# u with q1 and q2 with q0 multiplied in 256 columns, scores of a head pair issued alternately, small transfers moved back

## The edit

u and q1 (and q2 and q0) lie in two neighbouring banks of PSUM, group by group side by side (`out_at`), and one matmul of 256 columns reads 128 columns of one block's chunk and 128 of the other's, through an access pattern that spans two ring slots (`own_half`). Squares, Gelu and scaling read their 128 columns of each group from there (`own_groups`, `own_heads`). VectorE makes the head scales of q2 and q0 together. The bias, residual and averaging inputs are issued behind chunk 21 instead of before chunk 11. The scores of heads 2p and 2p+1, which use the rows 0 to 63 and 64 to 127 of the array, are issued alternately (`score_pair`).

```diff
@@ -65,7 +65,7 @@
 GRAINS = 4 * len(SPLIT_BLOCKS)
 
 
-BANKS = {"v1": (0, 1, 2, 3), "u0": (6,), "q1": (7,), "q2": (0,), "q0": (1,), "k0": (6, 7), "k1": (0, 1, 2, 3), "gv0": (6, 7),
+BANKS = {"v1": (0, 1, 2, 3), "u0": (6,), "q1": (6,), "q2": (0,), "q0": (0,), "k0": (6, 7), "k1": (0, 1, 2, 3), "gv0": (6, 7),
          "k2": (0, 1, 2, 3), "v0": (6, 7), "v2": (0, 1, 2, 3)}
 
 
@@ -385,14 +385,26 @@
             b, kind, g, a = TILES[t]
             return BANKS[f"{kind}{g}"][a]
 
-        def before_in_bank(t):
-            return max((x for x in range(t) if bank_of(x) == bank_of(t)), default=None)
-
-        def free_after(t):
-
-            if t in KQ_TILES:
-                return kq_scaled, KQ_TILES.index(t) + 1
-            return act_evac, ACT_TILES.index(t) + 1
+        def own_tile(t):
+            return TILES[t][1] in "qu"
+
+        def banks_of(t):
+            return (bank_of(t), bank_of(t) + 1) if own_tile(t) else (bank_of(t),)
+
+        def free_before(t):
+
+            old = [x for x in range(t) if set(banks_of(x)) & set(banks_of(t)) and not (own_tile(t) and own_tile(x) and x > t - 2)]
+            ends = ((kq_scaled, KQ_TILES), (act_evac, ACT_TILES))
+            return [(s, max(z.index(x) for x in old if x in z) + 1) for s, z in ends if any(x in z for x in old)]
+
+        def own_groups(t):
+
+            z = ps[:, bank_of(t), 0:1]
+            return bass.AP(z.tensor, z.offset + P * ((t - T_U) % 2), [z.ap[0], [2 * P, GROUPS], [1, P]])
+
+        def own_heads(t):
+            z = ps[:, bank_of(t), 0:1]
+            return bass.AP(z.tensor, z.offset + P * ((t - T_U) % 2), [z.ap[0], [2 * P, GROUPS], [HEAD, 2], [1, HEAD]])
 
 
 
@@ -512,13 +524,15 @@
             load(rows[:], rows_d, gmlp_loaded)
             load(sguw[0:Q], sguw_d, gmlp_loaded)
             load(wmask[0:Q], wmask_d, gmlp_loaded)
+            for c in range(RING, 2 * RING):
+                chunk(c)
             for j in range(COLS):
                 sp.dma_start(s_bias[j * G:(j + 1) * G, :], vecs_d[0:Q, V_SBIAS + j].rearrange("(r t) -> t r", r=GROUPS),
                              allow_slow_non_contiguous=True).then_inc(bias_loaded, 16)
             for j in range(COLS):
                 load(xres[j * G:(j + 1) * G], xres_d.rearrange("(r t) (j c) -> t j r c", r=GROUPS, j=COLS)[:, j], xres_loaded)
             load(mats[:], mats_d[:, 1:3, :], mats_loaded)
-            for c in range(RING, N_CHUNKS):
+            for c in range(2 * RING, N_CHUNKS):
                 chunk(c)
             for n in range(2):
                 sp.wait_ge(y_done, n + 1)
@@ -669,7 +683,11 @@
                     act.wait_ge(kq_summed, i - 1)
                 else:
                     act.wait_ge(sq_added, KD)
-                act.activation(sq[:, i % 2, 0:n], ps[:, bank_of(t), 0:n], ACT.Square).then_inc(kq_squared, 1)
+                if own_tile(t):
+                    act.activation(sq[:, i % 2, 0:n].rearrange("p (r n) -> p r n", r=GROUPS), own_groups(t), ACT.Square)\
+                        .then_inc(kq_squared, 1)
+                else:
+                    act.activation(sq[:, i % 2, 0:n], ps[:, bank_of(t), 0:n], ACT.Square).then_inc(kq_squared, 1)
 
             def evacuate(t):
 
@@ -679,7 +697,7 @@
                 act.wait_ge(rstd_ready, 1)
                 if kind == "u":
                     for r in range(GROUPS):
-                        ins = act.activation(u[:, r * P:(r + 1) * P], ps[:, bank_of(t), r * P:(r + 1) * P], ACT.Gelu,
+                        ins = act.activation(u[:, r * P:(r + 1) * P], own_groups(t)[:, r, :], ACT.Gelu,
                                              scale=rstd[:, col + r:col + r + 1])
                     ins.then_inc(act_evac, 1)
                 elif kind == "v":
@@ -954,7 +972,8 @@
                 for t in tiles_in(b):
                     a = TILES[t][3]
                     if n % 4 == 0:
-                        pe.wait_ge(*free_after(before_in_bank(t)))
+                        for z in free_before(t):
+                            pe.wait_ge(*z)
                     for e in range(2):
                         k = 2 * (n % 4) + e
                         ws = slice(e * W, (e + 1) * W)
@@ -968,19 +987,20 @@
             def own_half(t, half):
 
                 c = 2 * TILES[t][0] + half
-                if half == 0 and before_in_bank(t) is not None:
-                    pe.wait_ge(*free_after(before_in_bank(t)))
+                if half == 0:
+                    for z in free_before(t):
+                        pe.wait_ge(*z)
                 pe.wait_ge(*raw_ready(c))
-                w = raw(c).rearrange("p (k j n) -> p k j n", k=4, j=COLS)
+                pe.wait_ge(*raw_ready(c + 2))
+                one, other = raw(c), raw(c + 2)
                 for k in range(4):
                     for r in range(GROUPS):
                         kk = 4 * half + k
-                        ins = quads(bank_of(t), P * r, P, xq, kk, r, lambda j: w[:, k, j, :], kk == 0 and r == 0, kk == KD - 1)
-                ins.then_inc(proj_done if half else chunk_done, 1)
-
-            def own_block(kind, g):
-                for half in range(2):
-                    own_half(tiles_in(block_of(kind, g))[0], half)
+                        bank, at = out_at((bank_of(t), bank_of(t) + 1), r)
+                        ins = quads(bank, at, 2 * P, xq, kk, r, lambda j: bass.AP(
+                            one.tensor, one.offset + k * W + P * j, [one.ap[0], [other.offset - one.offset, 2], [1, P]]),
+                            kk == 0 and r != 1, kk == KD - 1)
+                ins.then_inc(proj_done if half else chunk_done, 2)
 
             def turn_kq(i):
                 n = width_of(TILES[KQ_TILES[i]][1])
@@ -1000,19 +1020,21 @@
                                         one, start=True, stop=True)
                 ins.then_inc(stat_ready, 1)
 
-            def scores(hd):
-                p, r0 = hd // 2, HEAD * (hd % 2)
-                hr = slice(r0, r0 + HEAD)
-                bank = SCORE[hd % 2]
-                if hd >= 2:
-                    pe.wait_ge(softmax_in, hd - 1)
-                pe.matmul(ps[:, bank, 0:N0], qT[hr, 0, p, :], kT0[hr, p, :], start=True, stop=True)
+            def score_pair(p):
+
+                if p >= 1:
+                    pe.wait_ge(softmax_in, 2 * p)
+                rows_of_head = [slice(HEAD * e, HEAD * e + HEAD) for e in range(2)]
+                for e, hr in enumerate(rows_of_head):
+                    pe.matmul(ps[:, SCORE[e], 0:N0], qT[hr, 0, p, :], kT0[hr, p, :], start=True, stop=True)
                 for g, kT in ((1, kT1), (2, kT2)):
                     for r in range(CLASSES):
                         sl = slice(SLOT * r, SLOT * r + SLOT)
-                        ins = pe.matmul(ps[sl, bank, N0 + (g - 1) * P:N0 + g * P], qT[hr, g, p, sl],
-                                        kT[hr, p, r * P:(r + 1) * P], start=True, stop=True)
-                ins.then_inc(scores_done, 1)
+                        for e, hr in enumerate(rows_of_head):
+                            ins = pe.matmul(ps[sl, SCORE[e], N0 + (g - 1) * P:N0 + g * P], qT[hr, g, p, sl],
+                                            kT[hr, p, r * P:(r + 1) * P], start=True, stop=True)
+                            if (g, r) == (2, CLASSES - 1):
+                                ins.then_inc(scores_done, 1)
 
             def weigh(hd):
                 hc = slice(HEAD * hd, HEAD * hd + HEAD)
@@ -1062,9 +1084,8 @@
             own_half(T_U, 0)
             row_norms()
             own_half(T_U, 1)
-            own_block("q", 1)
-            own_block("q", 2)
-            own_block("q", 0)
+            own_half(T_U + 2, 0)
+            own_half(T_U + 2, 1)
             pe.wait_ge(ident_loaded, 16)
             grain(4)
             turn_kq(0)
@@ -1146,8 +1167,7 @@
 
 
             pe.wait_ge(tr_used, len(KQ_TILES))
-            scores(0)
-            scores(1)
+            score_pair(0)
             pe.wait_ge(act_evac, len(ACT_TILES))
             pe.wait_ge(cat_ready, 1)
             for hd in range(HEADS):
@@ -1160,8 +1180,8 @@
                     if i == 1:
                         ins.then_inc(chunk_done, 1)
                 turn_probs(hd)
-                if hd + 2 < HEADS:
-                    scores(hd + 2)
+                if hd % 2 == 0 and hd + 2 < HEADS:
+                    score_pair(hd // 2 + 1)
                 if hd == HEADS - 1:
                     turn(TR_B, b_nat[:, 0:2 * P], P, (b_ready, 1))
                 if hd >= 1:
@@ -1437,12 +1457,17 @@
             def head_scales(i, n):
 
                 _, kind, g, a = TILES[KQ_TILES[i]]
-                n, m = (GROUPS, 2) if kind == "q" else (n, HEADS)
-                col = S_Q if kind == "q" else S_G0 if g == 0 else 0
-                sums = st_m[:, 0:n * m].rearrange("p (n h) -> p n h", n=n)
                 v.wait_ge(kq_summed, i + 1)
-                link(v.scalar_tensor_tensor(out=sums, in0=sums, scalar=1 / HEAD, in1=eps_sq[:, col:col + n].unsqueeze(2)
```

(35 more changed lines are left out.)

## The computation

```python
def mixer_ab(h, w_in, sgu_g, sgu_b, sgu_w, sgu_bias, q_g, k_g, w_out):
    proj = h @ w_in                         # (512, 1024) @ (1024, 1024 + 9 * 512)
    a = gelu(proj[..., :1024])
    u, v = a[..., :512], a[..., 512:]
    a_out = chunked_spatial_gating(u, layer_norm(v, sgu_g, sgu_b), sgu_w, sgu_bias)
    qkv = proj[..., 1024:].reshape(bn, s, 3, 3, 8, 64)
    for g in range(3):                      # windows 128, 512, 2048; rates 1, 4, 16
        q = apply_rope(rms_norm(qkv[:, :, 0, g], q_g[g]), pos)
        k = apply_rope(rms_norm(qkv[:, :, 1, g], k_g[g]), pos)
        o, l = dilated_group_attention(q, k, qkv[:, :, 2, g], rate, n_back)
    ...                                     # merge of the groups by softmax of l
    return concatenate([a_out, b_out], -1) @ w_out

# layer 0: x += mixer_ab(rms_norm(x)); x += swiglu(rms_norm(x))
# layer 1: x += mixer_cd(rms_norm(x)); x += swiglu(rms_norm(x))
```

## Where the time went without the edit

| what | before |
|---|---|
| time, median of 3 (lowest to highest) | 443.98 us (442.98 to 445.76) |
| profiled execution, its own time / span of its slowest core | 444.62 / 442.8 us |
| spans of cores 0 to 7 | 422.4, 431.7, 442.8, 442.6, 442.6, 441.7, 421.7, 430.7 us |
| their mean granted clock | 0.979, 0.96, 0.912, 0.916, 0.909, 0.911, 0.979, 0.964 |
| core 2: TensorE / VectorE / ScalarE busy | 417.4 (94%) / 126.4 (29%) / 102.4 us (23%) |
| core 2: matmuls of u, q1, q2, q0 (768 of 128 columns) | start 34.8 us, end 73.2 us, 24.9 us of work |
| core 2: the same stage, small matmuls of the row norms inside it | 3.0 us |
| core 2: grains 4 and 5 with the first transpose of q | 73.2 to 79.3 us |
| core 2: VectorE from the sums of q1 to its scaled tile (L1434 to L1453) | 59.83 to 63.05 us |
| core 2: GpSimd's rotation of q1 (L569 to L573) | 63.22 to 65.16 us |
| core 2: DMA share 34 to 88 us, bytes moved | 0.93 to 1.00, about 320 GB/s |

### Profiler output for the unedited kernel

How to read it: one execution, slowest core, us unless ns; L and a number is a source line. 1 busy time by engine, 2 the same in 40 slices (tenths; PEclk the granted TensorE clock), 3 DMA queues, 4 the chain that set the end, 5 groups by cost and what they waited for, 6 DMA issues and landing times.

```text
span 442.8 us, 10463 instructions; the slowest of 8 cores (421.7 to 442.8 us)
## 1 busy us (share of the span) xinstructions
PE 417.4 (94%) x4741; PEld 290.7 (66%) x4741; DVE 126.4 (29%) x302; ACT 102.4 (23%) x187; POOL 62.3 (14%) x90
## 2 busy tenths in 40 slices
PE   6899667999999999999998999999999969999997
PEld 6799566899799799767554556755546656433432
DVE  2751046551972760113110000010011493210000
ACT  3740331523612441534102010100010212001100
POOL 1100011440184081000000000000000491000000
PEclk9699889999999999999988888888888886999999
DMA  7999999993344439895999999999996999999940
GB/s 159 306 328 326 258 320 330 342 340 118 96 107 135 138 98 259 264 289 167 269 270 303 334 343 333 345 333 342 341 319 200 289 323 310 297 321 345 338 142 24
DMA packets 20908, 116.22 MB, mean 262 GB/s; under 512 B 3264, under 2 KB 4512, under 8 KB 9216
## 3 DMA queue, kind: packets, MB, share of 16 engines
q1 hardware_dynamic: 20720, 115.30, 82.1%
q10 hardware_dynamic: 144, 0.26, 0.2%
HBM read 115.29 MB, written 0.26 MB: 261 GB/s over the span
## 4 chain that ended last, share of the span: by engine, by line
PE 89%; DVE 3%; issue 3%; DMA 2%; POOL 1%; ACT 1%; SPq 0%; DVEq 0%; POOLq 0%; ACTq 0%
PE ps L1053 36%; PE ps L1265 15%; PE ps L872 10%; PE ps L874 9%; PE ps L873 9%; PE ps L883 4%; DMA ring<-w_all 2%; DVE c_acc L1674 1%; PE ps L1009 1%; PE ps L1013 1%; PE ps L1022 1%; POOL taps_pool L602 1%; DVE c_acc L1669 1%; PE ps L1317 1%; PE ps L1027 1%
## 5 line engine op out<-in xcount | busy, mean ns | idle before, releaser
L872 PE MATMUL ps<-w_hi,xg 128*128 128x512 f32 (+1 forms) x172 | 71.3, 414 | 3.1 <-DVE w_lo L1475 3.1
L874 PE MATMUL ps<-w_lo,xg 128*128 128x512 f32 (+1 forms) x172 | 69.1, 402 | 0.0
L873 PE MATMUL ps<-w_hi,xg 128*128 128x512 f32 (+1 forms) x172 | 69.1, 402 | 0.0
L1053 PE MATMUL ps<-ring,xT_g 128*32 128x256 f32 (+2 forms) x944 | 54.3, 386 | 3.6 <-ACT sil L792 1.9
L872 PEld LDWEIGHTS ps<-w_hi,xg 128*128 128x128 f32 (+1 forms) x172 | 46.8, 272 | 6.5 <-issue 3.8
L873 PEld LDWEIGHTS ps<-w_hi,xg 128*128 128x128 f32 (+1 forms) x172 | 47.0, 273 | 2.8
L874 PEld LDWEIGHTS ps<-w_lo,xg 128*128 128x128 f32 (+1 forms) x172 | 46.9, 273 | 3.0
L1053 PEld LDWEIGHTS ps<-ring,xT_g 128*32 128x32 f32 x944 | 32.7, 124 | 21.2 <-issue 2.9
L1053 PE MATMUL ps<-ring,cat 128*32 128x128 f32 (+1 forms) x960 | 36.7, 311 | 10.3 <-issue 10.3
L1428 DVE TENSOR_TENSOR w_lo<-ring,w_hi 128x1024 fp32r<-128x1024 f32 x24 | 30.6, 1280 | 54.3 <-ACT w_hi L623 54.1
L1053 PE MATMUL ps<-extra,xT_g 128*32 128x256 f32 (+2 forms) x672 | 42.5, 409 | 0.0
(11 more groups left out here) (178 smaller groups left out, 418.6 us busy)
## 6 DMA issues: line engine op xcount, KB each, us to landing
ring<-w_all SPq DMA_DIRECT2D x50, 1024.0 KB, 14.4
extra<-w_all SPq DMA_DIRECT2D x29, 1024.0 KB, 11.5
w_raw<-w_all SPq DMA_DIRECT2D x12, 1024.0 KB, 12.2
ring<-w_all SPq DMA_DIRECT2D x14, 768.0 KB, 9.0
xT<-xT_d SPq DMA_DIRECT2D x8, 256.0 KB, 7.6
ring<-w_all SPq DMA_DIRECT2D x8, 256.0 KB, 7.8
extra<-w_all SPq DMA_DIRECT2D x2, 768.0 KB, 7.6
extra<-w_all SPq DMA_DIRECT2D x2, 512.0 KB, 23.7
```

Of the source, the lines that this page charges most:

```text
L872: pe.matmul(o, x_hi, hi, start=first, stop=False)
L873: pe.matmul(o, x_lo, hi, start=False, stop=False)
L874: return pe.matmul(o, x_hi, lo, start=False, stop=last)
L1053: ins = pe.matmul(o, x[:, k, G * r:G * (r + 1)], columns_of(j), start=first, stop=last, skip_group_check=True)
```

## Forecast, written ahead of the run

TensorE, busy 94% of the slowest core's span, was taken as the bound. 9 us gained in the blocks less 2.5 given back, plus 3 to 4 from scores, made about 10 us off: 434 us, 8 times in 10 between 427 and 441.

## Measured

The kernel now needs 2.7% less time.

| | before | after |
|---|---|---|
| time, median (lowest to highest) | 444.49 us (442.98 to 445.76) | 432.48 us (431.63 to 433.02) |
| ratio, 95% interval | | 0.9729 (0.9692 to 0.9767) |
| profiled execution / its slowest core | 444.62 / 442.8 us (core 2) | 433.02 / 431.2 us (core 1) |
| weight load and matmul pairs on a core | 4741 | 4357 |
| the four own-row blocks, first matmul to grain 4, mean of the 8 cores | 38.9 us | 27.6 us |

The kernel got 12.0 us faster. Whatever the kernel, executions differ in how many cores are granted 0.81 of the clock behind 210 us, so the times compared in the experiments are those of executions in which every core's mean clock was 0.95 or more, and beside them stands the median span of all cores with such a clock.

What follows compares the result with a forecast made beforehand.

Steps and rivals of the forecast that it cites:

- the main term: u and the three q blocks, 41 to 73 us: halving 768 pairs to 384 cuts instruction-fetch stops, 9 us gained.
- Blocks of the own rows: u and q blocks: 384 pairs take 23 to 24 us, against 25 us plus 10.3 us of stops; 9 us gained.
- The 1 to 2 us of stops: In the u and q blocks, stops of TensorE expected to remain with half the instructions: 1 to 2 us.
- Given back behind them: At q's second transpose, TensorE waits about 2.5 us: q2's and q0's chain takes 8 to 9 us, grains 4 and 5 6 us.
- Scores of a head pair together: Attention stage: heads on different row halves, issued alternately, overlap in part; 0.8 to 1 us a pair, 3 to 4 us in all.
- Small transfers: Small transfers moved back bring chunk 11 forward and cost nothing later; no gain of their own was put in figures.
- The clock later: From 240 to 360 us, the slowest cores stay bound by TensorE at a clock of 0.81, as before.
- The rival, a clock of 0.81 from 60 us on for lack of stops: TensorE at 0.81 from 60 us through 130 us of grains: up to 30 us less 10 added, 460 us; slower given 0.04.

## Review

### Why the prediction held, and where it was off

The forecast was 434 us in a range of 427 to 441, and the kernel took 432.48 (before 444.49). The mechanism of the main term was right. That the total came within 2 us is luck in part: less was lost to stops than forecast, more was given back behind them, and a clock that the forecast had wrong gave 2.7 us.

**The main cause is the number of TensorE instructions in the four blocks of the core's own rows.** The prediction read four stops of TensorE, each after 127 or 128 pairs of weight load and matmul and labelled "issue", as instruction fetches behind a full DMA queue. That was right, but for the first, which comes after 198 pairs: the point 128 pairs before it passed with a short stop or none. The changed kernel has 384 pairs instead of 768 there and no stop, and the blocks took 27.6 us instead of 38.9. With the same changed kernel, but each matmul of 256 columns issued as two of 128, the stops came back after every 128 pairs and the blocks took 39.5 us. With the kernel before and the weight transfers held back, 474 pairs in a row ran without a stop. In the kernel before, each of the four resumes on the slowest core came 1.4 to 1.6 us after the end of a packet of 16 KB on the instruction queue. Moving the small transfers alone left the stops as they were: 10.3 us on the slowest core before, 10.3 us on a core with them moved.

The Trainium skill, "Runtime: NRT & Kernel Launch", section "Instruction fetch mechanics", says that instructions come in blocks of 16 KB, 256 of them, through a DMA queue of the sequencer's own. The trace agrees: 128 pairs are 256 instructions, and each packet of that queue has 16,384 bytes. The page also calls the cost of crossing a block mostly hidden. Here it was 0.87 to 3.87 us per block on the slowest core, where pairs take 29 ns and data fill the DMA engines, and where nothing else moved it was hidden on seven cores of eight; the measurement decides.

**Term by term, on the slowest cores of the two profiles:**

- Blocks of the own rows: 9 us forecast to be gained, 10.4 us measured (38.3 to 27.9 us). The 384 pairs took 23.8 us as forecast (23 to 24), but as a mean of 56 ns at the full clock and of 6.8 us at half clock. The 1 to 2 us of stops that were left in the sum did not occur: with 96 pairs of 256 columns in 5.39 us, a block of 128 pairs gives the fetch 7.2 us instead of 3.7 (an estimate from these rows), and the fetches came 5.1 to 8.3 us apart on the slowest core before. In the place of stops came a wait that the forecast lacked. The next block, k0, uses the bank of q1, and VectorE scales q1 behind the splits of chunk 10, which arrives late: 0.59 us on the slowest core, 1.5 us in the mean and 3.22 us at most, in the execution that was profiled.
- Given back behind them: 2.5 us forecast, 5.4 us measured (17.6 to 23.0 us from grain 4 to the end of grain 8). The step was mis-sized, in two terms. The chain from the end of the blocks to q2's transpose was put at 8 to 9 us and took 10.4 (62.96 to 73.35 us), so the wait was 3.5 us. The rows show where it grew: two operations of GpSimd's rotation took 1.15 and 1.26 us, and 0.29 us each when VectorE wasn't splitting a chunk beside them, 1.8 us more in all. And the forecast left out that TensorE, after standing still, ran at half clock (granted 0.50) from 74 to 77 us, passes at 0.43 us apart instead of 0.23.
- Scores of a head pair together: 3 to 4 us forecast, 4.6 us measured (34.1 to 29.5 us, means over the cores). The overlap was complete rather than partial: two heads take 1.23 us, as one did. With the scores alone changed the kernel took 0.9834 of the time before (0.9756 to 0.9912). The Trainium skill, "TensorE: Matmul & The Clock Gate", section "Part 3: Packing small matmuls — row/col tiling", says that matmuls on different tiles of the array run concurrently; the trace agrees for the halves of rows 0 to 63 and 64 to 127 here.
- Small transfers: "cost nothing later" and gain nothing by themselves. Moved alone they gave 0.9964 of the time before (0.9928 to 0.9999). But the forecast missed what they are worth beside the wide blocks. With the wide blocks and without the new order, chunk 11 landed at 63.75 us on one core, and the splits of it, which stand in ScalarE's and VectorE's order ahead of q0's squares and q2's sums, held q2's transpose until 73.74 us. Grains 4 to 8 took 24.7 us so, and 22.4 and 21.4 us in the two profiles of the changed kernel, with the new order.
- The clock later: the forecast kept the slowest cores at 0.81 from 240 to 360 us. This step missed. In the profile after, all eight cores had 0.81 and 1.00 in turns (0.87 on the slowest from 240 to 280 us), and from the first SwiGLU to the end the slowest core took 223.8 us instead of 226.5. In another execution of the same kernel no core had 0.81. Without it this part takes the same with and without the change: 211.2 us with all of it, 211.4 us with the small transfers alone (means over eight cores). So 2.7 us of the 11.6 between the two slowest cores are the clock of these two executions, and 8.9 us the change, against about 10 forecast (the terms above, less 0.8 us by which the blocks began later). The clock's part hangs on which core is the slowest: in the mean of the eight cores this stretch took 220.0 us before and 221.0 after. In executions in which the cores kept a mean clock of 0.96 or more, the change was worth more: 420.7 and 421.9 us against one of 434.1, and 13.1 us on the median core.

**The rival, a clock of 0.81 from 60 us on for lack of stops, began and did not last.** Six of the eight cores had 0.81 for 11 to 15 us between 49 and 66 us in the profile after, inside or just behind the blocks without stops, where no core had it before. But it ended there: the slowest core, one of the two without it, had 1.00 from 88 to 211 us, and grains 9 to 27 took 91.7 us in the mean against 91.6 before. In another profile of the same kernel no core had 0.81 at all, nor in one of the wide blocks alone, so what brought it is open.

### What to carry to other kernels

If TensorE stops at equal counts of instructions (128 pairs here), with "issue" as the releaser, while DMA is full, the instruction stream is the bottleneck: make each small matmul wider, so that fewer instructions carry the same columns. Compare the time in which 128 pairs are used up with the distance of the packets on the instruction queue; at 7.2 us against 5.1 to 8.3 us wide pairs are only just slow enough, and later stages of this kernel still stop (below). Before merging blocks, follow the chain of the block that now ends later (split, sums, scales, rotation) and price what stands ahead of it in each engine's order, chunk arrivals and the reuse of its bank included. Heads of 64 rows on both halves of the array belong side by side in issue order.

### What the runs showed of the hardware that was not expected

- A packet of 16 KB of instructions takes 0.9 to 1.7 us on the DMA engines, yet TensorE stood for up to 5.0 us per 128 pairs with data queued (the kernel before, core 1), and not at all in 15 us with the queues empty.
- The same stops stand in later stages, behind pairs of 192 and 256 columns too. Between 216 and 400 us the four cores of the profile before that had no 0.81 lost 5.7 to 7.4 us to them, and the four at 0.81 at most 2.0 us. That fits a clock that leaves the fetches more time; no run changed the clock alone. The changed kernel, in the profile without any 0.81, still lost 5.5 to 6.5 us there.
- Two of GpSimd's operations on 128x48 took 1.14 to 1.30 us instead of 0.29 whenever VectorE had just begun a split (1.23 us); in the profile after, this happened on every core in the rotation of q2.
- Alternating matmuls of 64 rows between the halves of the array halved their time fully: 2.4 us to 1.23 us a pair of heads, with 32 small pairs in 0.6 us, 19 ns a pair.
- The lower granted clock of 0.81 came to pairs of cores (2 and 3, 4 and 5 in the profile before), for some 150 us, with the other pairs at 1.00, and in the profile after to all cores in turns of 4 to 21 us. The Trainium skill, "TensorE: Matmul & The Clock Gate", section "Seeing it yourself", describes a limit of 13/16 that takes the whole die. The level agrees (0.81); in these traces the other pair of cores of the same die kept 1.00 over the same stretch, and some executions had it nowhere.
- Between 240 and 320 us a core at 1.00 had TensorE busy 38.7 and 39.5 of 40 us with a DMA share of 1.00 (core 0 before), and one at 0.81 had it busy 40.0 of 40 (core 2). From the first SwiGLU to the end the one took 211.4 us and the other 226.5.
